# w_mod streamed past silu(c) in column groups, and an opening that goes channel block by channel block

## What was changed

Each tile of w_mod is no longer the weights but the moving side: silu(c) of both conditions, padded with zeros to 32 columns, is loaded, and 128 columns of w_mod stream past. Channel block k writes to partitions 32 (k mod 4) and on, so that a tile is 8 matmuls in 4 column groups. ScalarE copies the resulting rows of a pair of tiles, and one small matmul for each tile sums the four groups and turns the rows into columns. VectorE has no additions for w_mod any more. In the opening x is loaded ahead of the weights, in four pieces; the squares of all tokens lie in one buffer and are added by VectorE; the norm takes two parts in place of three. Shift and scale of channel block k are made together, its normalised state follows, and the v and k products of that block for all tokens are added at once into 4 PSUM banks, two of which hold two parts. All of v and k is done before the first q. The late tiles of w_mod are pairs of rows at the places where the pieces of VectorE's work stood.

```diff
-MAC_COLS = 2 * P
-MAC_KTS = KT * P // MAC_COLS
+EARLY = 2
+XCHUNKS = 4
+XK = KT // XCHUNKS
+GROUPS, ROWS = 4, 32
...
-                for j in range(KT):
-                    self.mod(0, KT + j)
-                    if j and j % 2 == 0:
-                        self.modsum(self.groups[-1])
-                    self.mac(0, j // 2, j % 2, 0)
-                    self.mac(0, j // 2, j % 2, 1)
-                    if j == 3:
-                        self.x_after = len(self.tiles)
-                    if 3 <= j < KT - 1:
-                        it += [("square", 2 * j - 6), ("square", 2 * j - 5)]
-                    if j == KT - 2:
-                        it += [("stat", 0, 0), ("stat", 0, 1), ("stat", 0, 2)]
-                self.modsum(self.groups[-1])
                 v, k = self.tile("v", 0, 0), self.tile("k", 0, 0)
                 slots, stacks = queries(0)
                 keys = k[0][1]
-                it += [("rstd", 0, 0), ("modv", 0, 0, 2 * KT), ("norm", 0, 0, 0, KT)]
-                it += [("rstd", 0, 1), ("norm", 0, 1, 0, KT), v[0], k[0]]
-                it += [("rstd", 0, 2), ("norm", 0, 2, 0, KT), slots[0], v[1], k[1], v[2], slots[1]]
+                early = [self.pair(0, j, KT + j) for j in range(KT)]
+
+                def modulated(j):
+                    return [("row", early[j], 0), ("row", early[j], 1), ("modsum", early[j]), ("modk", j)]
+
+                it += [("square", j) for j in range(KT)]
+                it += [("stat", 0, 0), ("stat", 0, 1), ("rstd", 0, 0), ("rstd", 0, 1)] + modulated(0)
+                for j in range(KT):
+                    if j < KT - 1:
+                        it += modulated(j + 1)
+                    it += [("norm0", j), ("first", j)]
+                it += [v[0], k[0], v[1], v[2], k[1], k[2]] + slots
                 modulate()
-                it.append(k[2])
                 fill(1)
...
+                shared = item[0] == "slot" and item[1].layer == 0 and item[1].kind in "vk"
+                if shared and item[2] == 2:
+                    with_ = item[1].parts[1]
+                    part.s, part.bank, part.off, with_.frees = with_.s, with_.bank, with_.w, False
+                else:
+                    part.s, part.bank, slots = slots, slots % BANKS, slots + 1
...
+def stat_parts(layer):
+
+    if layer == 0:
+        return [(0, MAIN), (MAIN, CTX + OUTER)]
+    return [(1, LAT), (MAIN, CTX)]
+
+
+NORM0 = (2, 0, 1)
...
             sp.dma_start(vec[:], vec_in).then_inc(vec_got, 16)
+            for n in range(XCHUNKS):
+                k = slice(n * XK, (n + 1) * XK)
+                sp.dma_start(xs[:, k], xs_in[:, k]).then_inc(x_got[n], 16)
+                sp.dma_start(xo[:, k], xo_in[:, k]).then_inc(x_got[n], 16)
             for t in plan.tiles:
-                if t.raw == plan.x_after:
-                    sp.dma_start(xs[:], xs_in).then_inc(x_got, 16)
-                    sp.dma_start(xo[:], xo_in).then_inc(x_got, 16)
                 load(t)
-                if t.raw == plan.startup:
+                if t.raw == plan.tables_after:
...
+                elif kind == "row":
+
+                    pair, e = item[1:]
+                    if e:
+                        act.wait_ge(row_done, pair.tiles[1].mod + 1)
+                        wait(act, mod_done, pair.n)
+                        act.activation(rows_s[:], rows_of(pair), ACT.Copy).then_inc(rows_kept, 1)
+                elif kind == "norm0":
+
+                    k = item[1]
+                    act.wait_ge(moda_ready, moda_count(0, k))
+                    for part in NORM0:
+                        name, col, w, _ = norm_parts(0)[part]
+                        s = 1 if col == MAIN else 0
+                        h = hf[:, hf_of(part, k), 0:w]
+                        shift = modv[:, 0, k, s:s + 1]
+                        act.wait_ge(xn_ready, norm_before(0, part, k) + 1)
+                        act.activation((hS if name == "x" else hO)[:, 0, k, col:col + w], h, ACT.Identity,
+                                       bias=shift).then_inc(hh_ready, 1)
+                        if part == 2:
+                            act.activation(h, h, ACT.Identity, bias=shift).then_inc(hf_ready, 1)
...
-            def mac(t, step):
-
-                g = t.group
-                wait_raw(dve, t)
-                if t.half == step == 0 and g.n >= 2:
-                    dve.wait_ge(mod_done, plan.groups[g.n - 2].mod + 1)
-                for kq in range(step * MAC_KTS // 2, (step + 1) * MAC_KTS // 2):
-                    k = t.half * MAC_KTS + kq
-                    tile = raw_tile(t)[:, kq * MAC_COLS:(kq + 1) * MAC_COLS]
-                    for cond in range(g.conds):
-                        to = mod_acc[:, g.n % 2, cond, :]
-                        scale = silu_c[:, k, cond:cond + 1]
-                        if k == 0:
-                            dve.tensor_scalar(to, tile, scale, None, ALU.mult).then_inc(mac_done, 1)
-                        else:
-
-                            dve.wait_ge(mac_done, g.before + (k - 1) * g.conds + cond + 1)
-                            dve.scalar_tensor_tensor(out=to, in0=tile, scalar=scale, in1=to,
-                                                     op0=ALU.mult, op1=ALU.add).then_inc(mac_done, 1)
...
+                elif kind == "modk":
+
+                    k = item[1]
+                    dve.wait_ge(mod_done, plan.mods_before[item])
+                    for t in (k, KT + k):
+                        last = dve.scalar_tensor_tensor(
+                            out=modv[:, 0, t, :], in0=pM[:, 2 * t:2 * t + 2], scalar=0.5,
+                            in1=vec[:, V_BM + t:V_BM + t + 1].broadcast_to([P, 2]), op0=ALU.mult, op1=ALU.add)
+                    last.then_inc(modv_ready, 1)
+                    dve.wait_ge(modv_ready, k + 1)
+                    dve.scalar_tensor_tensor(
+                        out=mod_a[:, 0, k, :], in0=modv[:, 0, KT + k, :], scalar=1.0,
+                        in1=vec[:, V_NW + k:V_NW + k + 1].broadcast_to([P, 2]), op0=ALU.add, op1=ALU.mult)\
+                        .then_inc(moda_ready, 1)
+                elif kind == "norm0":
+
+                    k = item[1]
+                    dve.wait_ge(rstd_ready, STATS[0])
+                    dve.wait_ge(moda_ready, moda_count(0, k))
+                    for part in NORM0:
+                        name, col, w, a = norm_parts(0)[part]
+                        if part == 2:
+                            wait(dve, hl_pool, k - 1)
+                        elif k:
+                            dve.wait_ge(hl_dve, h_count(0, part, k - 1)[1])
+                        s = 1 if col == MAIN else 0
+                        dve.scalar_tensor_tensor(out=hf[:, hf_of(part, k), 0:w],
+                                                 in0=(xs if name == "x" else xo)[:, k, col:col + w],
+                                                 scalar=mod_a[:, 0, k, s:s + 1], in1=acc[:, a:a + w],
+                                                 op0=ALU.mult, op1=ALU.mult).then_inc(xn_ready, 1)
+                    for part in range(2):
+                        _, col, w, _ = norm_parts(0)[part]
+                        dve.wait_ge(hh_ready, norm_before(0, part, k) + 1)
+                        dve.scalar_tensor_tensor(out=hS[:, 1, k, col:col + w], in0=hf[:, hf_of(part, k), 0:w],
+                                                 scalar=modv[:, 0, k, part:part + 1],
+                                                 in1=hS[:, 0, k, col:col + w].bitcast(F32),
+                                                 op0=ALU.add, op1=ALU.subtract).then_inc(hl_dve, 1)
...
                 kind = item[0]
-                if kind == "mod":
-
-                    t = item[1]
+                if kind == "row":
+
+                    pair, e = item[1:]
+                    t = pair.tiles[e]
                     wait_raw(pe, t)
-                    wait(pe, modv_ready, t.modv)
-                    at = 2 * (t.layer * 3 * KT + t.i)
+                    wait(pe, rows_kept, pair.n)
+                    wait(pe, modv_ready, pair.rows_after)
                     for k in range(KT):
-                        last = pe.matmul(pM[:, at:at + 2], raw_tile(t)[:, k * P:(k + 1) * P], silu_c[:, k, :],
-                                         start=(k == 0), stop=(k == KT - 1))
+                        g = k % GROUPS
+                        last = pe.matmul(rows_of(pair)[g * ROWS:(g + 1) * ROWS, e * P:(e + 1) * P], silu_p[:, k, :],
+                                         raw_tile(t)[:, k * P:(k + 1) * P], start=(k < GROUPS),
+                                         stop=(k >= KT - GROUPS))
+                    last.then_inc(row_done, 1)
+                elif kind == "modsum":
+
+                    pair = item[1]
+                    pe.wait_ge(rows_kept, pair.n + 1)
+                    wait(pe, modv_ready, pair.sum_after)
+                    for e, t in enumerate(pair.tiles):
+                        at = 2 * (t.layer * 3 * KT + t.i)
```

(150 more changed lines are left out.)

147 lines of the change are left out of this document (74 added, 73 removed).

## The program it belongs to

```python
for l in range(DEPTH):                                   # 2 layers, D = 1024
    mod_x = silu(c) @ w_mod[l] + b_mod[l]                # 3 x 1024 columns: shift, scale, gate
    mod_c = silu(c_ctx) @ w_mod[l] + b_mod[l]
    hx = rms_norm(x, norm_w[l]) * (1 + scale_x) + shift_x
    hc = rms_norm(ctx, norm_w[l]) * (1 + scale_c) + shift_c
    px, pc = hx @ w_in[l], hc @ w_in[l]                  # b, c, u, z_a, q, k, v, z_b, g_a, g_b
    attn = windowed attention (3 blocks of 128 keys and 256 context keys, sink) 
    y_a = (b * conv3(c * u) * silu(z_a)) @ w_a_out
    y_b = (attn * silu(z_b)) @ w_b_out
    out = (sigmoid(g_a) * y_a + sigmoid(g_b) * y_b) @ w_o
    x = x + gate_x * out                                 # ctx the same way, in the first layer
return rms_norm(x, final_norm_w)
```

## Where the time went without the edit

| what | value |
|---|---|
| median of 3 runs | 764.28 us |
| span of the profiled execution, core 1 | 753.2 us |
| TensorE busy | 679.9 us (90%) |
| VectorE busy | 516.5 us (69%) |
| ScalarE busy | 274.0 us (36%) |
| GpSimd busy | 213.4 us (28%) |
| VectorE additions for w_mod, L1054, 128x256 from the raw buffers | 137.5 us, 230 instructions |
| first v product of TensorE | 67.38 us |

### Its profile

How to read it: one execution, slowest core, us unless ns; L and a number is a source line. 1 busy time by engine, 2 the same in 40 slices (tenths; PEclk the granted TensorE clock), 3 DMA queues, 4 the chain that set the end, 5 groups by cost and what they waited for, 6 DMA issues and landing times.

```text
span 753.2 us, 14629 instructions; the slowest of 8 cores (750.0 to 753.2 us)
## 1 busy us (share of the span) xinstructions
PE 679.9 (90%) x4752; PEld 664.0 (88%) x4752; DVE 516.5 (69%) x1057; ACT 274.0 (36%) x586; POOL 213.4 (28%) x122
## 2 busy tenths in 40 slices
PE   6565996999999999999999999999798879999995
PEld 6555896989989889999999999999698879999995
DVE  4489766666756776756655699989898884765323
ACT  1144654343344244343434331213333555232212
POOL 0244352213222142213222234334444752000000
PEclk9999998999999999999999999999899989999998
DMA  8972022112212022022212375553355465865770
GB/s 253 332 225 88 1 83 87 45 40 85 85 57 84 28 89 80 30 85 68 84 66 68 106 257 167 169 168 111 97 213 196 147 189 177 275 228 191 225 252 29
DMA packets 26906, 99.06 MB, mean 132 GB/s; under 512 B 2896, under 2 KB 4048, under 8 KB 26576
## 3 DMA queue, kind: packets, MB, share of 16 engines
q1 hardware_dynamic: 26688, 95.50, 39.1%
q10 hardware_dynamic: 144, 2.63, 1.1%
HBM read 97.59 MB, written 0.52 MB: 130 GB/s over the span
## 4 chain that ended last, share of the span: by engine, by line
PE 55%; DVE 19%; issue 13%; ACT 5%; DMA 4%; POOL 1%; DVEq 1%; SPq 0%; ACTq 0%; POOLq 0%
PE pp L1398 12%; PE pp L1400 12%; PE pp L1399 12%; PE pp L1408 11%; PE pS L1502 2%; DMA xo<-xo_in 2%; DMA raw<-wt 2%; DVE mx L1286 2%; DVE mod_acc L1054 2%; PE pS L1488 1%; PE pM L1444 1%; DVE hf L1165 1%; DVE cv L1085 1%; DVE acc L1142 1%; PE pS L1489 1%
## 5 line engine op out<-in xcount | busy, mean ns | idle before, releaser
L1398 PE MATMUL pp<-hS,ws 128*128 128x256 f32 (+2 forms) x832 | 265.5, 319 | 14.0 <-DVE hS L1171 4.2
L731 POOL TENSOR_TENSOR ws<-raw,ws 128x1024 fp32r<-128x1024 f32 x68 | 169.8, 2499 | 330.0 <-ACT ws L783 330.0
L1400 PE MATMUL pp<-hS,ws 128*128 128x256 f32 (+2 forms) x832 | 261.2, 314 | 0.0
L1399 PE MATMUL pp<-hS,ws 128*128 128x256 f32 (+2 forms) x832 | 261.0, 314 | 0.0
L1398 PEld LDWEIGHTS pp<-hS,ws 128*128 128x128 f32 x832 | 160.1, 192 | 16.8 <-issue 16.6
L1399 PEld LDWEIGHTS pp<-hS,ws 128*128 128x128 f32 x832 | 161.0, 193 | 0.1
L1400 PEld LDWEIGHTS pp<-hS,ws 128*128 128x128 f32 x832 | 160.5, 193 | 0.0
L1054 DVE SCALAR_TENSOR_TENSOR mod_acc<-raw,silu_c,mod_acc 128x256 f32<-128x256 f32 x230 | 137.5, 656 | 5.2 <-DMA raw<-wt 2.7
L783 ACT ACTIVATE ws<-raw 128x1024 fp32r<-128x1024 f32 x68 | 71.5, 1053 | 36.9 <-PE pp L1400 31.8
L916 ACT ACTIVATE tg<-pp 128x384 f32<-128x384 f32 (+2 forms) x48 | 18.2, 385 | 95.9 <-PE pp L1400 70.9
L1312 DVE TENSOR_TENSOR pt<-pS,pt 128x512 fp32r<-128x512 f32 (+1 forms) x56 | 31.4, 609 | 27.7 <-ACT pt L971 27.7
(11 more groups left out here) (162 smaller groups left out, 1028.1 us busy)
## 6 DMA issues: line engine op xcount, KB each, us to landing
raw<-wt SPq DMA_DIRECT2D x134, 512.0 KB, 4.5
more<-wt SPq DMA_DIRECT2D x38, 512.0 KB, 5.3
xs<-xs_in SPq DMA_DIRECT2D x1, 2568.0 KB, 14.8
x<-xs_in ACTq DMA_DIRECT2D x1, 2568.0 KB, 13.0
xo<-xo_in SPq DMA_DIRECT2D x1, 1016.0 KB, 17.3
out<-h_own SPq DMA_DIRECT2D x2, 256.0 KB, 2.5
mask_f<-mask_in SPq DMA_DIRECT2D x1, 384.0 KB, 8.0
cos_s<-cos_in SPq DMA_DIRECT2D x1, 320.0 KB, 7.4
```

The costliest lines, as they stand in the source:

```text
L731: pool.tensor_tensor(ws[:, t.ws(), 1], raw_tile(t), ws[:, t.ws(), 0].bitcast(F32), ALU.subtract)\
L1398: pe.matmul(o, hi, a[:, 0, k, c], start=first, stop=False)
L1399: pe.matmul(o, hi, a[:, 1, k, c], start=False, stop=False)
L1400: last = pe.matmul(o, lo, a[:, 0, k, c], start=False, stop=end)
```

## Expected

The opening was taken as bound by a chain, the hidden state waiting on w_mod tiles through VectorE, not by TensorE. 764 - 30 + 23 - 10 = 747 us, leaned to 744 us for better overlap, range 724 to 774.

## Timing with the edit

The kernel now needs 2.4% more time.

The changed kernel takes 783.7 us (783.27 to 783.99), the kernel before 764.75 us beside it: 1.0242 times as long, 95% interval 1.0216 to 1.0268. A second take gave 1.0264 (1.0204 to 1.0325). It is slower by some 19 us, and 744 us was forecast. The profile of the kernel before is of an execution that was not timed: wherever a time and a span are of one execution, the time lies 1.5 to 1.6 us above the span of the slowest core, and not 11 us, so the timed executions of the kernel before were some 9 us longer than the profiled one.

A forecast was written before the change was run, and what follows sets the result against it.

The forecast's parts named there:

- The opening: Start of the kernel up to the first q: x first and channel blocks started early, about 30 us gained.
- The price of 4.2 us: One channel block of v and k, priced by VectorE and ScalarE: normalising passes, low halves, modulation steps, handovers, about 4.2 us.
- the reciprocals of the norm: Before the channel blocks, with x loaded first in four pieces: squares, sums and reciprocals end near 27 us.
- the eight blocks: Channel blocks of v and k at the start of the kernel: all eight end near 62 us.
- the 18 products of a block: TensorE's v and k matmuls in one channel block: 18 x 0.138 = 2.5 us, plus the rows.
- The late tiles: 32 late w_mod tiles now on TensorE: 29 us rows and 9 us sums against 15 us before, 23 us more.
- A late tile: One late w_mod tile, 16 records on TensorE: 1.8 us one after another, half taken for overlapping column groups, 0.9 us.
- VectorE's relief: Tail of layer 0: VectorE loses its long additions and TensorE's gaps shrink, some 10 us back.
- two gaps of TensorE beside a busy VectorE: TensorE gaps of 2.8 and 2.7 us with VectorE at 9.9 and 9.2 of 10 us; they should shrink.
- The way to the other side that was named as the strongest: Column groups do not overlap, late rows cost 57 us, opening blocks 6 us each, about 785 us; slower given 0.17.

## Looking back

### Why the prediction was wrong

**The opening: 30 us of gain were forecast, and it cost 12 us. This is the main cause.** For each of eight channel blocks TensorE makes the rows of two w_mod tiles, ScalarE copies them, TensorE sums them, VectorE makes shift and scale, VectorE and ScalarE make the norm, and TensorE the v and k products. The prediction priced a block by the work of VectorE and ScalarE, 4.2 us, as if blocks ran beside each other on the engines. Measured: 10.5 us a block. In the plan the norm of block k stands behind the modulation of block k+1. Each engine works through its items in that one order, so VectorE and ScalarE begin the norm of block k only after the shift and scale of block k+1; these wait for rows and sums on TensorE, and these stand on TensorE behind the products of block k-1. So all of it became one chain: products 4.4 us, rows 1.1, copy and sums 1.5, shift, scale and norm 3.5, then the next products. The data asked for none of that. With nothing but the norm moved one place forward a block took 5.0 us, the first attention scores came at 107.6 us in place of 141.0 (128.8 before the change), and the core ended at 738.0 us where the kernel before ends at 750 us on cores of the same clock. What failed is the step from the work of a block to its period, made without following one block through all the queues. The price of 4.2 us itself was not far off for a plan that overlaps, but even that plan gains 128.8 - 107.6 = 21.2 us and not 30: the reciprocals of the norm end at 31.2 us where 27 was forecast, and the eight blocks then take until 74.3 us, 43 us where 35 were forecast.

**The clock of the opening.** The prediction priced the 18 products of a block at 2.5 us, the rate of a stretch at full clock; they took 4.4 us. Between 40 and 100 us the granted clock was 0.67 to 0.83, with TensorE busy 12 of every 20 us and idle for 3.6 us ahead of each block's products, which then follow at 0.32 us (the 1.2 GHz level) and not 0.175 us (2.4 GHz). With idle time filled by 40 small matmuls a block the clock of the opening rose from 0.83 to 0.95 and its length fell by 8.9 us, while the chain remained; the move of the norm gained 33.4 us. The clock is a consequence of the gaps that the chain leaves, and the smaller share of the loss.

**The late tiles: 23 us of new TensorE time were forecast, and some 15 came.** That column groups overlap was right; the size was off. A late tile was priced at 0.9 us and takes 16 x 0.041 = 0.65 us: rows and sums take 20.2 + 8.1 us, where the sums before took 13.6. With half of the late rows left out the kernel's three stages between the first scores and layer 1 were 4.9 us shorter. The Trainium skill, "TensorE: Matmul & The Clock Gate", section "Measured speedup vs the span model", gives 2.38 times for three column tiles 512 wide. The trace agrees that column tiles overlap: four groups, 128 wide and in f32, take 0.041 us a record, and the records of layer 1, most of them 128 wide and untiled, 0.114 us, which is 2.8 times; the two factors are not of one measurement, since here each untiled matmul also loads 128 columns of weights and each tiled one 32.

**VectorE's relief: 10 us were forecast, and some 8 came, less than half of it as shorter waits.** VectorE's busy time fell from 516.5 to 362.4 us. The three stages between the first scores and layer 1 grew by 6.3 us, 8.4 us less than the 14.7 us of new work. Of these, 3.4 us are idle time of TensorE (20.6 us before, 17.2 us after). The rest goes with the granted clock: in the stage between the first and the last residual addition it was 0.91 before and 1.00 after, and TensorE's busy time fell from 66.5 to 61.8 us with 63 records more; whether the lighter VectorE kept the clock up was not tested. The prediction read two gaps of TensorE beside a busy VectorE as its doing. One of them, a wait of 2.7 us for the sum of squares, is gone. The other, at the attention's split, is not: in that stage VectorE's busy time fell from 98.3 to 32.1 us, and TensorE's idle time stayed at 4.8 and 4.9 us (102.6 - 97.8 and 105.8 - 100.9).

**The sum.** 12.2 us in the opening, 6.3 us until layer 1 and 0.5 us in layer 1 make the 19 us. The way to the other side that was named as the strongest (column groups without overlap, late rows of 57 us, 785 us) came within 2 us of the time by luck: the groups overlapped, and the late rows took 20.2 us.

### What to carry to other kernels

Where every engine walks one list, the place of an item in the list is a dependency: follow one block through all the queues before pricing it, and put each consumer ahead of the next block's producer if that producer waits for another engine. Work taken off a busy engine helps only where that work, and not a hand-over, ended the idle time of the engine that sets the pace. Gaps in TensorE's work can cost twice: in this opening the products behind them ran at 0.32 us and not at 0.175 us.

### What the runs showed of the hardware

A second round of four matmuls in the same four column groups is cheap: 16 records of a w_mod tile took 0.65 us and 8 records 0.43 us in the timeline, and in elapsed time a left-out record saved 0.019 us. Small bf16 matmuls whose result nobody reads were enough to raise the granted clock of the opening from 0.83 to 0.91 over the cores to 0.95 to 0.97 of full speed.
